# A fused encoder block: six gate tiles moved from ahead of block 1's attention into it, and another split of the expert sums between TensorE and VectorE

### What does this kernel compute?

```python
# T = 512 tokens, D = 1024, everything float32
proj = x @ w_in                      # q/k/v of two attentions, and 2048 gate columns
ya = gqa_attention(...)              # 8 heads
yb = diff_attention(...)             # 4 heads, two softmaxes each
gates = sigmoid(gate_logits + b_gate)
merged = gates[:, :, 0] * (ya @ w_proj_a) + gates[:, :, 1] * (yb @ w_proj_b)
h = layer_norm(ALPHA * x + merged @ w_out)
# PEER: for each token 8 heads x 16 chosen experts of 16384
a = einsum('td,thkd->thk', h, take(u_table, experts))
w = gelu(a) * gates_of_experts
y = einsum('thk,thkd->td', w, take(v_table, experts))
out = layer_norm(ALPHA * h + y)
```

### Which lines change?

Two more pieces, so 6 tiles, move from ahead of block 1's attention into it: 18 and 18 instead of 24 and 12. The six last E groups of block 0 have 1, 1, 2, 1, 1, 2 of their four sums by VectorE instead of 2, 3, 2, 2, 3, 3 (8 sums instead of 15). Among the steps of block 1 up to its y_tiles stand eleven groups as before, but all eleven have three of four sums by VectorE, where nine of them had two (33 sums instead of 24); the last of them, a G2 behind attend14, is now a D3 and an S3 inside the attention. One later G3 is split into a D3 and an S3.

```diff
--- before.py
+++ after.py
@@ -98,19 +98,20 @@
 
 
 SECOND_ORDER = [
-        "D3", "q_tiles", "S3", "G3", "q_copy", "attend0", "late_tile0", "D2", "attend1", "late_tile1", "late_copy0",
-        "S2", "D2", "attend2", "late_tile2", "late_copy1", "S2", "D2", "attend3", "late_tile3", "late_copy2", "S2",
-        "attend4", "late_tile4", "late_copy3", "D2", "attend5", "late_tile5", "late_copy4", "S2", "D2", "attend6",
-        "late_tile6", "late_copy5", "S2", "attend7", "late_tile7", "late_copy6", "D2", "attend8", "late_tile8",
-        "late_copy7", "S2", "D2", "attend9", "late_tile9", "late_copy8", "S2", "attend10", "late_tile10",
-        "late_copy9", "D2", "attend11", "late_tile11", "late_copy10", "S2", "attend12", "late_copy11", "subln",
-        "attend13", "sigmoid", "attend14", "G2", "y_tiles", "y_copy", "branches", "G3", "merge", "m_tiles", "m_copy",
-        "outproj", "ln1_rows", "G3", "ln1", "h_tiles", "h_copy", "query0", "G3", "qq_copy0", "keys0", "query1",
-        "s_copy0", "top0", "qq_copy1", "keys1", "cand0", "best0", "query2", "s_copy1", "chooseA0", "exp0",
-        "chooseB0", "chooseC0", "G1", "qq_copy2", "keys2", "top1", "query3", "s_copy2", "qq_copy3", "keys3",
-        "s_copy3", "cand1", "best1", "G0", "chooseA1", "exp1", "chooseB1", "chooseC1", "top2", "G0", "cand2",
-        "best2", "chooseA2", "exp2", "chooseB2", "chooseC2", "G0", "top3", "cand3", "best3", "chooseA3", "exp3",
-        "chooseB3", "chooseC3", "ln2_rows"]
+        "D3", "q_tiles", "S3", "G3", "q_copy", "attend0", "late_tile0", "D3", "late_tile1", "late_copy0", "attend1",
+        "late_tile2", "late_copy1", "S3", "D3", "late_tile3", "late_copy2", "attend2", "late_tile4", "late_copy3",
+        "S3", "D3", "attend3", "late_tile5", "late_copy4", "S3", "late_tile6", "late_copy5", "attend4", "late_tile7",
+        "late_copy6", "D3", "late_tile8", "late_copy7", "attend5", "late_tile9", "late_copy8", "S3", "D3", "attend6",
+        "late_tile10", "late_copy9", "S3", "D3", "late_tile11", "late_copy10", "attend7", "late_tile12",
+        "late_copy11", "S3", "D3", "late_tile13", "late_copy12", "attend8", "late_tile14", "late_copy13", "S3", "D3",
+        "attend9", "late_tile15", "late_copy14", "S3", "attend10", "late_tile16", "late_copy15", "D3", "attend11",
+        "late_tile17", "late_copy16", "S3", "attend12", "late_copy17", "subln", "attend13", "sigmoid", "attend14",
+        "y_tiles", "y_copy", "branches", "G3", "merge", "m_tiles", "m_copy", "outproj", "ln1_rows", "G3", "ln1",
+        "h_tiles", "h_copy", "query0", "D3", "qq_copy0", "keys0", "S3", "query1", "s_copy0", "top0", "qq_copy1",
+        "keys1", "cand0", "best0", "query2", "s_copy1", "chooseA0", "exp0", "chooseB0", "chooseC0", "G1", "qq_copy2",
+        "keys2", "top1", "query3", "s_copy2", "qq_copy3", "keys3", "s_copy3", "cand1", "best1", "G0", "chooseA1",
+        "exp1", "chooseB1", "chooseC1", "top2", "G0", "cand2", "best2", "chooseA2", "exp2", "chooseB2", "chooseC2",
+        "G0", "top3", "cand3", "best3", "chooseA3", "exp3", "chooseB3", "chooseC3", "ln2_rows"]
 
 BATCHES = SLOTS // BATCH
 
@@ -132,19 +133,16 @@
                   "chooseA2", "exp2", "chooseB2", "early_tile4", "early_tile5", "E0", "early_copy4", "early_copy5",
                   "chooseC2", "early_tile6", "E0", "early_copy6", "top3", "early_tile7", "E1", "early_copy7",
                   "cand3", "best3", "early_tile8", "E1", "early_copy8", "chooseA3", "exp3", "chooseB3",
-                  "early_tile9", "E0", "early_copy9", "chooseC3", "early_tile10", "early_tile11", "E2",
-                  "early_copy10", "early_copy11", "early_tile12", "early_tile13", "early_tile14", "E3",
-                  "early_copy12", "early_copy13", "early_copy14", "rope1", "early_tile15", "early_tile16", "E2",
-                  "early_copy15", "early_copy16", "early_tile17", "early_tile18", "E2", "early_copy17",
-                  "early_copy18", "early_tile19", "early_tile20", "E3", "early_copy19", "early_copy20",
-                  "early_tile21", "early_tile22", "early_tile23", "E3", "early_copy21", "early_copy22",
-                  "early_copy23"])
+                  "early_tile9", "E0", "early_copy9", "chooseC3", "early_tile10", "early_tile11", "E1",
+                  "early_copy10", "early_copy11", "early_tile12", "E1", "early_copy12", "rope1", "early_tile13",
+                  "early_tile14", "E2", "early_copy13", "early_copy14", "early_tile15", "E1", "early_copy15",
+                  "early_tile16", "E1", "early_copy16", "early_tile17", "E2", "early_copy17"])
 
 
 DONE = batches(FIRST_ORDER)
 assert batches(ORDER) == BATCHES == DONE + batches(SECOND_ORDER), (batches(ORDER), BATCHES, DONE, batches(SECOND_ORDER))
 
-LATE_PIECES = 8
+LATE_PIECES = 6
 
 LOOP_CH = LATE_PIECES
 LAST_BY_DVE = 2
```

### What did one profiled run look like?

One profiled execution on the slowest core, in us unless ns is written; L12 is line 12 of the kernel. 1 busy time (PEld: TensorE's weight loads), 2 busy tenths in 40 slices (PEclk: granted clock), 3 DMA queues, 4 the chain that ended last, 5 costly groups with the idle time before them and its releaser, 6 DMA issues.

```text
span 1761.2 us, 15763 instructions
## 1 busy us (share of the span) xinstructions
PE 1360.7 (77%) x4836; PEld 797.0 (45%) x4836; DVE 1325.1 (75%) x3103; ACT 406.4 (23%) x913; POOL 602.8 (34%) x518
## 2 busy tenths in 40 slices
PE   8999889997998765698878775897787766556654
PEld 7866776663664642244465332443563322111111
DVE  2523288898877589976886897977767979888887
ACT  0133122213442122355111222553112210000000
POOL 0000034443333111444433452554333545544340
PEclk9999999998999886798989887898899987867788
DMA  7535479999999966899999999999999999999995
GB/s 279 239 120 194 186 305 421 421 400 395 396 382 378 412 256 257 329 417 421 384 416 421 421 421 410 394 421 413 416 418 421 421 419 422 422 421 422 421 421 221
DMA packets 99124, 649.66 MB, mean 369 GB/s; under 512 B 10464, under 2 KB 12000, under 8 KB 23520
## 3 DMA queue, kind: packets, MB, share of 16 engines
q0 software_dynamic: 73728, 536.90, 74.2%
q1 hardware_dynamic: 25312, 111.76, 16.2%
HBM read 646.52 MB, written 2.10 MB: 368 GB/s over the span
## 4 chain that ended last, share of the span: by engine, by line
PE 39%; DVE 26%; DMA 26%; issue 4%; ACT 3%; POOL 1%; DVEq 0%; SPq 0%; POOLq 0%; ACTq 0%
DMA ring<-in_uv,idx 17%; PE psum L1494 14%; DVE ring L1018 9%; PE psum L1285 9%; DMA proj<-in_w_chunks 5%; PE psum L1270 4%; PE psum L1456 3%; DMA wbuf<-in_w_chunks 2%; PE psum L1356 2%; PE psum L1423 2%; DVE y_dve L1040 2%; PE psum L1386 2%; DVE proj L1018 2%; PE psum L1435 1%; PE psum L1373 1%
## 5 line engine op out<-in xcount | busy, mean ns | idle before, releaser
L704 POOL DMA_INDIRECT ring<-in_uv,idx x440 | 516.2, 1173 | 1023.2 <-PE psum L1494 658.4
L1494 PE MATMUL psum<-ring,proj 128*128 128x512 f32 x1108 | 595.8, 686 | 226.5 <-DVE proj L1035 144.5
L1018 DVE CUSTOM_DVE_ANT_0 ring<-ring,h 128x1024 f32<-128x1024 f32 x440 | 523.8, 1223 | 84.7 <-DMA ring<-in_uv,idx 80.9
L1494 PEld LDWEIGHTS psum<-ring,proj 128*128 128x128 f32 x1108 | 226.8, 215 | 547.6 <-issue 238.0
L1207 ACT ACTIVATE gelu<-dots 128x2 f32<-128x2 f32 x256 | 51.4, 203 | 827.8 <-DVE dots L1018 826.9
L1040 DVE SCALAR_TENSOR_TENSOR y_dve<-ring,wts,y_dve 128x1024 f32<-128x1024 f32 x163 | 208.9, 1281 | 2.2 <-DVE wts L1027 0.3
L1494 PE MATMUL psum<-proj 128*128 128x512 f32 x180 | 107.8, 736 | 49.3 <-DVE proj L1035 46.4
L704 POOL DMA_INDIRECT proj<-in_uv,idx x72 | 86.1, 1196 | 96.4 <-PE psum L1494 80.1
L1018 DVE CUSTOM_DVE_ANT_0 proj<-proj,h 128x1024 f32<-128x1024 f32 x72 | 87.3, 1224 | 19.2 <-DMA proj<-in_uv,idx 18.6
L1285 PE MATMUL psum<-wbuf,proj 128*128 128x256 f32 x432 | 100.3, 386 | 0.0
L837 DVE TENSOR_REDUCE negmax<-psum 128x1 f32<-128x512 f32 x64 | 42.6, 686 | 63.4 <-PE psum L1356 63.3
(11 more groups left out here) (179 smaller groups left out, 1464.9 us busy)
## 6 DMA issues: line engine op xcount, KB each, us to landing
wbuf<-in_w_chunks SPq DMA_DIRECT2D x28, 1024.0 KB, 13.9
proj<-in_w_chunks SPq DMA_DIRECT2D x26, 1024.0 KB, 14.4
ring<-in_w_in SPq DMA_DIRECT2D x16, 1024.0 KB, 10.2
ring<-in_w_chunks SPq DMA_DIRECT2D x10, 1024.0 KB, 4.7
wbuf<-in_w_in SPq DMA_DIRECT2D x9, 1024.0 KB, 8.8
ring<-in_uv,idx POOLq DMA_INDIRECT x440, 14.3
work<-in_w_chunks SPq DMA_DIRECT2D x16, 256.0 KB, 15.9
proj<-in_w_in SPq DMA_DIRECT2D x3, 1024.0 KB, 8.8
```

Source lines behind the costliest of these rows:

```text
L704: nc.gpsimd.indirect_dma_start(out=slot(n), out_offset=None, in_=uv_d, in_offset=bass.IndirectOffsetOnAxis(ap=idx[c % 2][:, i:i + 1], axis ...
L1018: ins = v.tensor_tensor_reduce(out=u, in0=u, in1=h[B // BATCHES % 2][:], scale=1.0, scalar=0.0, op0=ALU.mult, op1=ALU.add, accum_out=dots[ ...
L1494: ins = t_.matmul(bank[j][:], diag_of(n), slot(n)[:, D + j * 512:D + (j + 1) * 512], start=False, stop=False, skip_group_check=True)
```

### What were the times without the change?

| | before |
|---|---|
| median of 3 runs | 1761.09 us (1758.83 to 1761.77) |
| the profiled execution | 1762.97 us, span 1761.2 us |
| TensorE busy (matmul) | 1360.7 us, 77% |
| VectorE busy | 1325.1 us, 75% |
| ScalarE busy | 406.4 us, 23% |
| GpSimd busy | 602.8 us, 34% |
| bytes moved | 649.66 MB, mean 369 GB/s |

### What happened to the run time?

The edit hardly moved the run time (+0.5%).

The changed kernel takes 1768.36 us (median of 6 runs, 1760.39 to 1778.08) against 1759.96 us (1755.45 to 1764.31, 6 runs) for the kernel before: ratio 1.005, 95% interval 1.0026 to 1.0073. It is slower, by 8.4 us of median.

What follows compares the result with a forecast made beforehand. The prediction took TensorE and DMA as near-limits ahead of block 1's attention, with gathers ending that stretch, and TensorE and VectorE about level inside. It summed -5 and +7 to about +2 us, forecasting 1763 us, range 1752 to 1773.

Steps and rivals of the forecast that it cites:

- three chances: Whole kernel: faster by over 0.2% 0.29, within 0.2% 0.34, slower by over 0.2% 0.37.
- The sum: Whole kernel: -5 us ahead of block 1's attention plus +7 us from its start to y_tiles, about +2 us.
- its two terms: -5 us ahead of block 1's attention; +7 us from the attention's start to y_tiles.
- The stretch ahead ends by gathers, so only two piece loads, 5 us, come off.: Ahead of block 1's attention: only DMA's share leaves the path, two 1 MB loads at about 420 GB/s, 5 us.
- A side sum: Ahead of block 1's attention: VectorE loses seven sums and nine diagonals, -11.7 us.
- Inside the attention TensorE's +5.6 us and VectorE's +8.9 us of work average to +7 us.: Block 1's attention start to y_tiles: the stretch grows by both engines' additions averaged, +7 us.
- Each waits for the other more often.: Inside block 1's attention: VectorE comes about level with TensorE, so the two engines wait for each other more often.
- The DMA had idle time, so that the two loads moved in fit.: Inside block 1's attention: DMA, a little idle at 385 GB/s, has room for the two loads moved in.
- Everything behind y_tiles only shifts.: Behind y_tiles: same work, bound by weight loads, top-k on VectorE and later gathers; it should only shift.
- Taking the last group out from in front of y_tiles changes where its time lies, not how much there is.: Just before y_tiles: moving the last group shifts its time without changing the amount.
- The way to the other side: Both stretches: relief ahead kept whole (-9 us), attention grows by TensorE's 5.6 us alone, kernel ends at about 1757 us.

### Why was the prediction right in its range and wrong in its mechanism?

The prediction forecast 1763 us (1752 to 1773) and slower as the likeliest of three chances, at 0.37. Measured: 1768.36 us, ratio 1.005 (1.0026 to 1.0073). The sum was +2 us, the measured difference of medians is 8.4 us; one of its two terms was mis-sized by more than that. That the range held is in part luck. Between the profiled executions the difference of 3.5 us is made of -9.85 up to the attention's first scores, +18.8 from there to y_tiles and -5.4 behind, where the sum had -5, +7 and 0: the term that was far too small was offset by two others.

**Main cause.** The gathers fill a ring of ten slots, which are worked through in groups of four; a slot is free again when TensorE or VectorE has summed it. Among the steps of the attention the change puts more late tiles between TensorE's sums (up to four, before up to two), and TensorE's one sum of a group is on the group's first slot. Gathers are issued in slot order, and in all nine groups that were changed there the next gather goes out only behind TensorE's sum, 6.8 to 12.3 us after VectorE's third. So GpSimd waits up to 17.8 us for that one slot, the last 12.3 of them with VectorE's three free; the DMA falls from 379 to 342 GB/s; the gathers come late for VectorE's dots, ScalarE's gelu and the exponential or the tile's copy behind it, and TensorE waits for those. The stretch from the first scores to y_tiles takes 140.4 us instead of 121.6. With nothing changed but which slot TensorE sums (the last instead of the first, same work on every engine), the stretch took 120.3 us and the kernel 1749.8 us, ratio 0.9936 (0.9908 to 0.9964). The same kind of exchange in the kernel before, which has 12 tiles there and two of four sums by VectorE, gave 1.0002 (0.9983 to 1.002).

Point by point:

- *The stretch ahead ends by gathers, so only two piece loads, 5 us, come off.* Borne out. The chain stood 3.7 us earlier in the changed kernel's trace before the first altered step (325.96 against 329.63 us), and 9.85 us earlier at the attention's start, so the stretch gave 6.2 us. One pair of traces doesn't give this closely: where nothing ahead of the attention differed from the changed kernel, it began between 410.1 and 415.5 us, and where nothing differed from the kernel before, between 416.3 and 423.9. The last gather on the chain of the stretch holds it for 20.4 us instead of 9.9, and TensorE is idle there for 16.7 us instead of 10.5. Putting the seven sums ahead back on VectorE left the kernel at 1.005 (1.0036 to 1.0063). A side sum, that VectorE is relieved by 11.7 us there, counted nine diagonals; it loses five (11 in the rows of the stretch before, 6 after), as the groups with one sum by VectorE have theirs made by ScalarE, so it is 10.4 us. The forecast doesn't rest on it.
- *Inside the attention TensorE's +5.6 us and VectorE's +8.9 us of work average to +7 us.* This is the step that failed. It measured +18.8 us. The additions of work themselves were about right: VectorE's busy time there rose by 7.2 us (96.9 to 104.1). TensorE's rose by 14.2 us (112.7 to 126.9), but by 3.3 us where the slots were exchanged and the granted clock stayed at 0.99. Neither is paid as it was taken: the kernel before with all eleven groups at three of four sums by VectorE, and its 12 tiles, ran faster, 0.9963 (0.9946 to 0.9981), with the stretch at 117.5 us. What was paid instead is a wait for a resource that no busy share shows, the order in which ring slots come free.
- *Each waits for the other more often.* True as words, but the prediction counted busy time and never asked which engine frees the slot that the next gather needs, nor how far TensorE's instruction for it stands behind tiles. GpSimd, which issues the gathers, waited 55.6 us for TensorE in that stretch of the kernel before, 11.1 us at the longest. That would have shown the dependence, though not its price, which was nothing measurable in that kernel.
- *The DMA had idle time, so that the two loads moved in fit.* They fit, but the DMA's busy share fell from 0.95 to 0.87 where it should have risen. With the last slot for TensorE it was 0.98.
- *Everything behind y_tiles only shifts.* Nearly: from y_tiles to the end of the span it is 1219.6 us before and 1214.2 after, 5.4 us less. The profiled executions of the kernels with the changed order lie between 1211.5 and 1216.1 us and those with the order before between 1219.6 and 1231.2, so part of it seems to belong to the new order behind or just in front of y_tiles. No run took that part alone; it stays open.
- *Taking the last group out from in front of y_tiles changes where its time lies, not how much there is.* Not so. In the kernel before TensorE waited 5.42 us there for that group's first diagonal, and its two sums then took 5.87 us at a granted clock of 0.63 instead of 3.63. The changed order is rid of this, 7.7 us by an estimate from these rows (5.42, and 5.87 less 3.63), and the stretch still grew by 18.8.
- *The way to the other side: the relief ahead is kept whole and the attention grows by TensorE's 5.6 us alone, 1757 us.* It did not happen, yet with the last slot for TensorE instead of the first the stretch does not grow at all (120.3 us against 121.6).

How the 20.1 us between the changed kernel (140.4) and the one with the last slot (120.3) are made up can be read from TensorE's rows: idle time 13.4 us (140.35 less 126.92) against 4.3 (120.32 less 116.06), so 9.2 us are waiting; and 10.9 us are the same 519 matmul records taking longer, 126.92 against 116.06 us, at a granted clock of 0.90 against 0.99. After a long wait TensorE runs at its lower level (1.2 of 2.4 GHz) for a while: in the kernel before it was idle for 10.45 us up to 416.28, and the granted clock was 0.50 from 414.60 to 419.99 us. In the changed kernel the first late tile behind a wait for a late exponential or copy took longer: the one at 452.71 us took 4.36 us at a granted clock of 0.82, the one at 493.62 took 6.18 at 0.59, the one at 526.21 took 5.14 at 0.69, where one at 1.00 takes 3.45.

The Trainium skill says in "Perfetto Trace Analysis", Tensor Engine Instruction, that GpSimd, like ScalarE and VectorE, takes its instructions strictly first in, first out. It says in "DMA: Bandwidth & Descriptors", Anatomy of one DMA, that a wait on a semaphore happens on the issuing sequencer before dispatch. The trace agrees with both: three free slots did not let a gather pass the one that stood waiting for 17.8 us, and ScalarE ran the copy of a late tile whose matmuls were done at 487.8 us only at 493.1, behind a gelu that waited for its dots until 493.0.

With one of the two halves alone the kernel did this: the tiles moved and the sums ahead as changed, but two of four sums by VectorE in the attention, 1.0023 (1.0006 to 1.004); three of four sums with the tiles as before, 0.9963 (0.9946 to 0.9981). The two together would be 0.9986, and the changed kernel is at 1.005: part of the harm is in the combination. In the first of them the stretch took 136.8 us, nearly as long as in the changed kernel, but for another reason: with nine sums more TensorE was busy for 132.0 us of it at a granted clock of 0.99. The changed kernel took these sums off TensorE and got nothing for it, because the stretch then went by the slots. Three of four sums by VectorE, 12 tiles and the last slot for TensorE were not run together, so what the exchange would give with few tiles and that split stays open. With TensorE's sum one tile sooner the whole change came out at 0.9997 (0.9977 to 1.0017).

### What carries over to other kernels?

Where an in-order queue refills a ring and several engines free its slots, look at when the first slot of each group comes free. Here it paid to give the first slots to the engine that came to them soonest, and the last one to the engine whose order had other work in front: 20.1 us of a stretch of 140.4. When work is moved into a stretch whose engines are all near full, don't add up busy times: follow one slot around its loop (sum, issue, landing, dot, activation, back) and see how far the instruction that frees it stands behind the new work. A split between engines can be good with one order and bad with another, so test the two together and apart.

### What did the runs show of the hardware?

- A wait costs TensorE twice: of 20.1 us lost in the stretch 9.2 were idle and 10.9 were the same matmuls at a lower granted clock (0.90 against 0.99). A late tile took 3.45 us at a granted clock of 1.00, and 6.18 and 6.39 us at 0.59 and 0.57 behind waits.
- The landing time of a 1 MB gather in the stretch hardly differs between the kernels (median 9.6 us after, 9.7 before; 13.0 with the last slot for TensorE), so the lost DMA time, a busy share of 0.87 instead of 0.95, is time with too few gathers issued and not a slower transfer. From 480.30 to 483.80 us the DMA moved nothing at all, with TensorE busy throughout at a granted clock of 1.00.
- With VectorE busy for 103 of 117.5 us (88%) the kernel was faster than the kernel before, with 97 of 121.6 us (80%): here the busier engine did no harm by itself.
